# Delta rule: VectorE makes the SiLU product of a step before the sum of the inverse's running product

**Profile.** How to read it: one execution, slowest core, us unless ns; L and a number is a source line. 1 busy time by engine, 2 the same in 40 slices (tenths; PEclk the granted TensorE clock), 3 DMA queues, 4 the chain that set the end, 5 groups by cost and what they waited for, 6 DMA issues and landing times. The chain is left out here.

```text
span 2105.3 us, 53277 instructions; the slowest of 8 cores (2094.3 to 2105.3 us)
## 1 busy us (share of the span) xinstructions
PE 1695.3 (81%) x19060; PEld 998.2 (47%) x19060; DVE 914.4 (43%) x1856; ACT 976.4 (46%) x2040; POOL 655.7 (31%) x1009
## 2 busy tenths in 40 slices
PE   0288998899999988888877487778748888899998
PEld 0045555555555544544455233334327466555663
DVE  2167777777777765666656323233222000000000
ACT  2256666666666655556554354444323233212320
POOL 7022222222122222132247654222605233222330
PEclk9999999999999999999986599999869899999999
DMA  6442222222222222112014342332634111110101
GB/s 200 151 126 75 70 87 87 77 82 87 77 87 78 86 77 91 47 57 62 2 32 121 122 140 96 116 137 94 200 126 136 50 51 61 61 61 22 49 31 60
DMA packets 58958, 182.85 MB, mean 87 GB/s; under 512 B 5520, under 2 KB 6736, under 8 KB 56400
## 3 DMA queue, kind: packets, MB, share of 16 engines
q1 hardware_dynamic: 58704, 179.45, 26.3%
HBM read 157.37 MB, written 22.05 MB: 85 GB/s over the span
## 5 line engine op out<-in xcount | busy, mean ns | idle before, releaser
L571 PE MATMUL ps<-uT,WinD 128*128 128x512 bf16 x1152 | 329.4, 385 | 43.1 <-DVE uT L814 18.8
L1634 POOL TENSOR_TENSOR aT<-rz 128x256 bf16<-128x256 f32 x256 | 157.2, 618 | 343.4 <-ACT rz L1587 341.9
L619 ACT ACTIVATE ABt<-ps 128x512 bf16<-128x512 f32 (+1 forms) x320 | 176.3, 551 | 148.0 <-PE ps L401 135.3
L1531 PE MATMUL ps<-nT,W1a 128*128 128x256 bf16 x1536 | 185.1, 286 | 38.5 <-ACT rz L1587 27.3
L1622 DVE TENSOR_TENSOR hr<-ps,hr 128x512 f32<-128x512 f32 x32 | 22.1, 692 | 432.9 <-PE ps L1544 432.9
L1531 PEld LDWEIGHTS ps<-nT,W1a 128*128 128x128 bf16 x1536 | 156.4, 103 | 66.4 <-issue 41.5
L742 DVE TENSOR_TENSOR XY<-ps,XY 128x256 bf16<-128x256 f32 x320 | 135.1, 422 | 102.7 <-PE ps L421 100.2
L970 POOL COPY prw<-prw 128x3 bf16<-128x3 bf16 x144 | 27.2, 189 | 472.3 <-PE ps L581 472.3
L1587 ACT ACTIVATE rz<-ps 128x256 f32<-128x256 f32 x256 | 97.4, 383 | 132.6 <-PE ps L1531 122.2
L581 PE MATMUL ps<-prw,dgw 128*128 128x512 bf16 x576 | 149.5, 382 | 2.1 <-ACT prw L704 1.5
L420 PEld LDWEIGHTS ps<-XY,ABt 64*64 64x64 bf16 x1280 | 65.4, 109 | 160.6 <-issue 160.2
(11 more groups left out here) (261 smaller groups left out, 4009.6 us busy)
## 6 DMA issues: line engine op xcount, KB each, us to landing
xtok<-xs SPq DMA_DIRECT2D x64, 512.0 KB, 4.1
xTq<-xsT SPq DMA_DIRECT2D x64, 512.0 KB, 4.5
stgA<-w_ff SPq DMA_DIRECT2D x47, 512.0 KB, 3.9
hr<-w_ff SPq DMA_DIRECT2D x17, 512.0 KB, 4.4
stgD<-w_in SPq DMA_DIRECT2D x8, 1028.0 KB, 6.0
xres<-xs SPq DMA_DIRECT2D x16, 512.0 KB, 5.3
out<-xres SPq DMA_DIRECT2D x16, 512.0 KB, 2.8
hn<-out SPq DMA_DIRECT2D x16, 512.0 KB, 5.1
```

The lines of the kernel that those rows point to most:

```text
L571: m = e.matmul(bank[:, 0:512], lhsT=Wc(kt, c0, c0 + 128), rhs=U[:, kt, :], start=(kt == 0), stop=(kt == 7))
L619: e.activation(out=ABt[l % 2][:].rearrange("p a h c -> p (a h c)")[:, 0:w], in_=ps[2][:, 0:w], func=AF.Copy).then_inc(s_AB, 1)
L1531: m = e.matmul(ps[z % 4][:, 0:SBT], lhsT=W1c(kt, ft), rhs=nT[ob % 2][:, kt, :], start=(kt == 0), stop=(kt == 7))
L1634: e.tensor_tensor(out=aT[ob % 2][:, ft, :], in0=rz[z % 2][:], in1=rz[z % 2][:], op=ALU.mult).then_inc(s_aT, 1)
```

**Starting point.**

| what | value |
|---|---|
| median of 3 runs | 2109.25 us (2107.69 to 2110.84) |
| the profiled execution's own time | 2107.66 us |
| its span on the slowest core | 2105.3 us |
| busy: PE / PEld | 1695.3 us (81%) / 998.2 us (47%) |
| busy: DVE / ACT / POOL | 914.4 us (43%) / 976.4 us (46%) / 655.7 us (31%) |
| XY sums on VectorE (L742) | 320, 422 ns each |
| SiLU products on VectorE (L873) | 160, 677 to 678 ns each (median of each form) |
| first and last XY sum begin | 144.0 us and 1174.0 us |
| gate products (own tiles only) | 763.6 us to 1084.4 us |

**Reference program.**

```python
    dqkv = causal_short_conv(dqkv, dn_conv_w[layer])      # 4 taps, then silu
    ...
    a_strict = jnp.where(strict, jnp.einsum('bhnid,bhnjd->bhnij', k_beta, k) * l_mask, 0.0)
    t_mat = a_strict + jnp.eye(CHUNK, dtype=f32)
    value = lax.linalg.triangular_solve(t_mat, v_beta, left_side=True, lower=True,
                                        unit_diagonal=True)
    ...
    o_dn = rms_norm(o_dn, dn_out_gain[layer]) * jax.nn.silu(dgate...)
```

**Modification.** In VectorE's list, in each step that has a SiLU product, the product (and its wait for the tanh) comes ahead of the inverse's work of that step (a sum XY in steps 1 to 5, a copy in steps 6 and 7, and its wait for PE) instead of behind it. The instructions and their number stay the same.

```diff
@@ -885,10 +885,10 @@
                             columns(tau // 4)
                         if st == 3 and tau % 4 == 0 and 0 <= tau // 4 - 1 < NSB:
                             decays(tau // 4 - 1)
+                        if a in SILU:
+                            silu(SILU[a])
                         if 0 <= tau - 6 < T:
                             level(tau - 6, st)
-                        if a in SILU:
-                            silu(SILU[a])
                         if 0 <= tau // 4 + 1 < NSB and (tau % 4, st) in UP:
                             u_part(tau // 4 + 1, UP.index((tau % 4, st)))
```

**Forecast.** The prediction took TensorE's list to bound the delta rule's stage. About 20 us gained in the own tiles and 3 us given back at step 5 made 2109 - 17 = 2092 us, 2075 to 2109 us in 8 of 10 cases.

**Effect.** Slower: a run takes 1.6% more time than it did.

| | before | after |
|---|---|---|
| median, 4 runs each on one chip | 2108.47 us (2107.03 to 2110.84) | 2143.1 us (2140.02 to 2145.97) |
| ratio, 95% interval | | 1.0163 [1.0145, 1.0181] |
| span of the profiled execution, slowest core | 2105.3 us | 2140.9 us |

The account below looks back on a forecast made before the run.

Parts of the forecast that it names:

- A projection's wait for the product in the own tiles shrinks by 0.34 us a stop and more, about 20 us.: Own tiles: TensorE waits 45.7 us in 46 stops for the SiLU product; moving it ahead of the sum gains about 20 us.
- In the first 48 slots the earlier product gains nothing.: First 48 slots: projections have steps to spare, so having the SiLU product earlier gains nothing there.
- The late sum costs nothing in most steps, and 3 us at the end of step 5, since the next wait takes up most of a delay.: XY sums: mostly needed about 2 us further on, no charge; step 5, with 26 waits of 15.3 us, charged 3 us.
- A sum comes about 0.6 us later.: VectorE's list: with the SiLU product ahead of it, each XY sum comes about 0.6 us later.
- TensorE is busy for about nine tenths of the stage.: Delta rule's stage: TensorE's list bounds it, busy about nine tenths and stopping mostly for VectorE and ScalarE.
- The way to the other side: a late tanh holds the sum, 16 us at step 5.: Step 5: late tanh delays the sum 0.6 us in 26 stops, 16 us; with 6 us gain, 2119 us; chance of slower 0.14.

**Why the prediction was wrong.**

The main cause: in the first 48 slots (one tile each, in eight steps) VectorE now makes the inverse's sum, which TensorE needs in the next step, behind a SiLU product that TensorE hardly waits for there (5.5 us in all of these slots before), and behind that product's tanh on ScalarE. These slots became 43.0 us longer. With the new order in step 1 of these slots alone the kernel took 31.6 us longer, with the new order in their step 5 alone 18.1 us longer; with the new order in the core's own 16 tiles alone it took 2097.2 us, ratio 0.9953 [0.9935, 0.9971].

- *A projection's wait for the product in the own tiles shrinks by 0.34 us a stop and more, about 20 us.* The mechanism was right, and so was the size of what it takes away: in the step compared, the wait fell from 0.98 to 0.64 us, and all waits of TensorE for the product from 45.7 to 23.7 us. It was not the gain. In the own tiles alone the new order gained some 10 us, and 7.9 us in the trace. In step 7 the product also went ahead of a copy that TensorE needs in the next slot, which the prediction left out: the waits for this copy rose from 0.5 to 17.3 us, and those for the product fell by 20 us (own tiles, means of 8 cores), so the copy took up most of what the product gave.
- *In the first 48 slots the earlier product gains nothing.* This was right: TensorE's waits for the product there were 5.5 us before and 4.0 us after.
- *The late sum costs nothing in most steps, and 3 us at the end of step 5, since the next wait takes up most of a delay.* This is the step that failed, in two places. For the sums of the own tiles it held (TensorE's waits for them 16.8 us before, 17.4 us after). Step 1 of the first 48 slots was left out, though TensorE wants its sum behind half a projection as well: it cost 31.6 us. And step 5 cost 18.1 us instead of 3 us. The absorption was real where VectorE was behind anyway (TensorE's wait for the copy of step 6 fell from 19.6 to 4.7 us, and in three slots of four the part of the slot with step 5 grew by 0.12 us at most with step 5 alone), but not in every fourth slot, where the product waits 0.9 us for its tanh.
- *A sum comes about 0.6 us later.* This was the product's own length, and it is the smallest part. Where the tanh was in time and nothing collided, a slot lost 0.2 to 0.35 us in step 1. Where the tanh stood behind a reload of ScalarE's table of 1.28 us, it lost 1.1 to 1.2 us; with the logarithms that cause the reloads left out, step 1 cost 19.4 us instead of 31.6 us. Where the order of two neighbours on VectorE turned, a square on GpSimd began 0.05 us ahead of a VectorE product instead of 0.29 us behind it, and that product took 1.54 instead of 0.69 us; with the square moved away 10.8 us came back.
- *TensorE is busy for about nine tenths of the stage.* On the slowest core before it was 0.86 in the first 48 slots and 0.81 in the own tiles. That its busy time could change was not considered: of the 43.0 us lost in the first 48 slots, 30.1 us are waits and 12.9 us are time in which TensorE ran its instructions more slowly, with 48.6 instead of 22.6 us at half clock.
- *The way to the other side: a late tanh holds the sum, 16 us at step 5.* This is in kind what happened at step 5, at 18.1 us, though in one slot of four and not at all of the 26 stops counted. It had been set against a gain, and without step 1.

The prediction looked at who waited for the product and took the wait for granted as removable. The other question, what the instruction that is moved back was releasing, it asked only of the places where the profile already showed a wait, and of the sums but not of the copy. TensorE waited 28.2 us for the sums of steps 1 to 4 before, and 56.4 us after.

**What to carry to other kernels.**

Swapping two instructions in an engine's list swaps their waits as well: ask of both when their inputs are ready and when their results are wanted, in each stage of the kernel separately. Here the new order helps in the own tiles, where the product is wanted in the next step (less so in step 7, where a copy is wanted too), and the old order is better in the slots before them, where the sum is wanted and the tanh is late. A swap also moves what other engines start, so look at which neighbours on GpSimd and VectorE will begin together.

**What the runs showed of the hardware.**

A VectorE product of two SBUF tiles (128x512, 32-bit inputs) that began 0.05 us after a GpSimd product of SBUF tiles took 1.54 us instead of 0.69 us; begun 0.29 us ahead of it, it took 0.69 us and the GpSimd product 1.29 us instead of 1.04 us. ScalarE's table reloads cost 1.28 us each, and the next function began 0.01 us behind one. With the logarithms that caused them left out, the old order took 2088.84 us, ratio 0.9904, though TensorE was the busiest engine in the delta rule's stage (0.86 of the first 48 slots on the slowest core before); so reloads there lay on the path. TensorE's granted clock fell to half (1.2 GHz) for 22.6 us of the first 48 slots before and for 48.6 us after, when TensorE stood idle for 30.1 us more; the same instructions took 12.9 us longer outside the idle time. Whether the additional idle time is what brought the clock down no run shows.
